# Two-layer streaming encoder on one core: five changes of order, and the sum A21 + A11 made by VectorE instead of an adding DMA

## The chip, the cores and the metric

The kernel runs on one core of a Trainium2 chip. The metric is the device time of one execution in microseconds (us). PE is TensorE's matmul side, DVE is VectorE, ACT is ScalarE, POOL is GpSimd, SP is SyncE, which issues most DMAs. Times below are of the kernel before.

## The reference

A trunk of two layers over 512 tokens of width 1024, fp32. Each layer is a SwiGLU FFN, a mixer, and a second FFN, each behind an RMS norm and added to the residual:

```python
x = x + 0.5 * swiglu_ffn(rms_norm(x, ffn1_norm[l]), ffn1_w_gate_up[l], ffn1_w_down[l])
x = x + mixer(rms_norm(x, mix_norm[l]))     # layer 0: windowed attention, layer 1: latent attention
x = x + 0.5 * swiglu_ffn(rms_norm(x, ffn2_norm[l]), ffn2_w_gate_up[l], ffn2_w_down[l])

def swiglu_ffn(x, w_gate_up, w_down):       # D_MODEL 1024, D_FF 2816
    g, u = jnp.split(x @ w_gate_up, 2, axis=-1)
    return (jax.nn.silu(g) * u) @ w_down
```

After the second layer comes a last RMS norm.

## The kernel before

**Stages.** The four FFNs are called f0 to f3. They run at about 19 to 361, 525 to 854, 886 to 1215 and 1460 to 1798 us; the first mixer lies between f0 and f1, the second between f2 and f3. The residual is kept transposed (xT: features on partitions, tokens along the row).

**An FFN.** Weights and activations are each split into a high and a low float32r part, and a product of two such pairs is three matmuls (high x high, high x low, low x high). An FFN is cut into 30 units (`UNITS`): gate units 0 to 9, down units 10 to 13, gate 14 to 21, down 22 to 25, gate 26 to 29. The block products of a unit are combined in the manner of Strassen: seven products of half the token count instead of eight, each 12 matmuls of 128x128 by 128x256, so 84 matmuls per unit. The products take their weights from six fills per unit, named FA (1024 columns), FB, FU, FC, FD and FE (512 each). Some are plain blocks of the weight and some are sums of blocks. A fill is made in two steps: ACT copies the high part (`high_fill`, L909), and DVE subtracts it from the source, which is the low part (`low_fill`, L1250). Gate units at the start of an FFN and down units at the start of their group also need sums of activation blocks, made on DVE in three steps (`mix`, L1258 to L1266) and split in the same way (L921 on ACT; L1271, L1276 and L1281 on DVE). Units 3, 5, 7, 9, 14, 17, 19 and 21 also carry such a mix for the down units to come.

**Sums of weights.** A unit's loads go to a chain buffer (`work`), to a buffer called single (block A21) and to a plain buffer (A11 and others, three in rotation, all in `r_all`). POOL makes the sums by DMAs that add while they write: `link` (L793), three per unit on the chain, each waiting for the fill before it, and `join` (L802), one per unit, which adds A11 into single for the fill FE. POOL's queue goes, per unit u: link(u), link(u+1), link(u+2), join(u+2).

**The evacuations.** PSUM results are read by ACT and DVE. In a gate unit DVE reads them at L1521, L1455, L1464 and L1492, multiplies by the norm's factor at L1443 and L1449, and by the silu of the gate at L1484; ACT makes the silu (L1004). Semaphores e_1 to e_7 tell PE that a bank has been read. In a down unit the result is added to the residual by `x_added` (L1430).

**Beginnings.** Unit 0 of an FFN isn't cut that way: `plain_tile` (L1922) makes its gate half (F) and its up half (T) as direct products over four pairs of feature blocks: F0 to F3 for the gate half, T0 to T3 for the up half, 12 matmuls each. `sums` (L1998) are the matmuls with ones that finish the sum of squares of the norm; POOL takes the power (L778) and the result is spread to all partitions by `spread`. In f0 the squares come from xT: eight on ACT (L945), seven additions on DVE (L1298).

**Ends.** In the last two units DVE and ACT have, beside their fills, the split of the last rows of the down weight (`low`, L1231 and L1237; high: L880 and L884), loaded by SP's `load`. Behind f0 and f2 SP also loads the rotary tables (L702, 128x1536 f32) for the mixer. At the end of f3 DVE transposes the residual back to tokens (L1425, 32x32 blocks), then follows the last norm, token tile by token tile.

**Order.** Every engine's program is written out by hand, so each engine does its work in the order of the code, and waits where a semaphore is not yet there.

Of the kernel before, what the change touches and what calls it, by code (L numbers as in the profile page):

```python
# [7 lines left out]
F32 = mybir.dt.float32  # L8
# [5 lines left out]
P = 128  # L14
# [118 lines left out]
CHAIN, SINGLE = 4, 3  # L133
A_21 = slice(3 * S, 4 * S)
# [45 lines left out]
COMBINED = combined()  # L180

# [150 lines left out]
def build(nc, x, gains, weights, a_sinks, consts, out):  # L332
# [3 lines left out]
    with ExitStack() as ctx:  # L336
# [73 lines left out]
        x_sum = view(8 * S, 4, HN)  # L410
        g_0 = [view(10 * S + i * HN, HN) for i in range(2)]
# [51 lines left out]
        single_sum = [sem(f"single_sum{i}") for i in range(SINGLE)]  # L463
# [85 lines left out]
        block = ctx.enter_context(nc.Block())  # L549

# [59 lines left out]
        def _(sp):  # L610
# [60 lines left out]
            def load(n, src):  # L671
                f, i = segment(n), n - SEG_AT[segment(n)]
                if n >= N_LAST and i < SLOTS:
                    for u in (NU - 3, NU - 2, NU - 1):
                        sp.wait_ge(chain_sum[(NU * f + u) % CHAIN], chain_count(f, u, 3))
                    for kind, u in (((FC, NU - 2),), ((FC, NU - 2), (FA, NU - 1)), ((FC, NU - 1),), ((FC, NU - 3),))[i]:
                        sp.wait_ge(fill_lo, fill_count(f, kind, u))
# [5 lines left out]
                w = r_raw if n >= N_LAST else w_raw  # L683
                dst = kv_raw(w, slot(n)).rearrange("p (k m) -> p k m", k=KKV) if m == KV_COLS else w[:, slot(n), 0:k, 0:m]
                sp.dma_start(dst, src).then_inc(raw_in[slot(n)], 16)

            def ffn(f, rows, part):
                for u in range(NU):
                    load_unit(f, u)
                    if f == FFNS - 1 and u == 4:  # L690
                        sp.wait_ge(acc_done, 6 * (KD - 1) + KKV - 1 + KQ - 1)
# [76 lines left out]
        def _(pool):  # L768
# [27 lines left out]
            def join(f, u):  # L796

                if u >= NU:
                    return
                pool.wait_ge(single_in[u % SINGLE], single_count(f, u))  # L800
                pool.wait_ge(plain_in[(u + 2) % 3], unit_count(f, u))
                pool.dma_start(single[u % SINGLE], plain[(u + 2) % 3][:, 0:S], accum_op=ALU.add  # L802
                               ).then_inc(single_sum[u % SINGLE], 16)

# [52 lines left out]
        def _(act):  # L857
# [1471 lines left out]
```

## Time and profile before

| | |
|---|---|
| median of 3 runs | 1839.78 us (1836.69 to 1848.03) |
| the profiled execution | 1842.45 us, span 1840.6 |
| PE busy | 1740.8 us (95%) |
| DVE busy | 1419.5 us (77%) |
| ACT busy | 954.6 us (52%) |
| POOL busy | 435.2 us (24%) |

The profile is of one execution. A row of the timeline gives the start, the shown duration and the idle time before, with what ended it. Matmuls overlap in an engine that takes the next before the last is done, so a row of 0.28 us does not mean that the next must wait that long; the distance of two starts is what counts. The same holds, less strongly, for DVE. PE at the higher of its two clock levels (2.4 GHz) is shown with a granted clock of 1.00, and mixtures with the lower one (1.2 GHz) lie between.

### The profile page before, as it was taken

Reading aid. Unit: us, or ns where it says so; the run is one execution under the profiler, and the core shown is the slowest. Engines: PE = TensorE matmul, PEld = TensorE weight load, DVE = VectorE, ACT = ScalarE, POOL = GpSimd, SP = SyncE. Lnnn points to the kernel's source line nnn. Section 1 sums busy time; section 2 is a strip of 40 time slices with the busy share of each in tenths; the row PEclk is TensorE's granted clock in tenths of the full one; section 3 lists DMA queues with packets and bytes.
Section 4 is the critical chain, followed back from the end, with each engine's and each line's share of the span. In section 5 each row is a group of like instructions: output and inputs, shape, how many; then the busy total and the mean of one; then the engine's idle time right before and its main releaser. Section 6 shows DMA issues by size and latency. Waiting matters only on the chain. (4 is left out here: it accounts for less than half of the span.)

```text
span 1840.6 us, 35232 instructions
## 1 busy us (share of the span) xinstructions
PE 1740.8 (95%) x12937; PEld 1627.3 (88%) x12937; DVE 1419.5 (77%) x2776; ACT 954.6 (52%) x1892; POOL 435.2 (24%) x495
## 2 busy tenths in 40 slices
PE   6899999899989999999999999989999899999987
PEld 6899999877879999998899999977867699999986
DVE  6887887667768878877788788756897678778778
ACT  4564654446646545545555455544465555455442
POOL 1333333101013333331233333300000033333310
PEclk9999999899989999999999999999999999999999
DMA  6899999443339999995599999844112389999951
GB/s 191 187 232 230 229 218 241 120 115 91 101 98 220 228 234 219 229 246 159 114 212 228 242 226 223 182 118 127 30 40 61 106 212 221 236 236 223 230 134 57
DMA packets 187081, 324.22 MB, mean 176 GB/s; under 512 B 24545, under 2 KB 58526, under 8 KB 186910
## 3 DMA queue, kind: packets, MB, share of 16 engines
q0 software_dynamic: 66816, 121.66, 38.7%
q1 hardware_dynamic: 118528, 198.55, 33.9%
q8 instruction: 105, 1.72, 0.4%
q10 hardware_dynamic: 1566, 1.74, 0.3%
q14 instruction: 66, 0.54, 0.1%
HBM read 193.70 MB, written 2.10 MB: 106 GB/s over the span
## 5 line engine op out<-in xcount | busy, mean ns | idle before, releaser
L1916 PE MATMUL bank<-h_all,w_all 128*128 128x256 f32 x2352 | 675.3, 287 | 46.2 <-DVE w_all L1250 18.1
L1917 PE MATMUL bank<-h_all,w_all 128*128 128x256 f32 x2352 | 669.5, 285 | 0.0
L1918 PE MATMUL bank<-h_all,w_all 128*128 128x256 f32 x2352 | 669.3, 285 | 0.0
L793 POOL DMA_DIRECT2D work<-r_all x348 | 305.1, 977 | 1012.1 <-DVE w_all L1250 644.6
L1916 PEld LDWEIGHTS bank<-h_all,w_all 128*128 128x128 f32 x2352 | 454.9, 193 | 57.2 <-DVE w_all L1250 38.6
L1918 PEld LDWEIGHTS bank<-h_all,w_all 128*128 128x128 f32 x2352 | 455.4, 194 | 0.0
L1917 PEld LDWEIGHTS bank<-h_all,w_all 128*128 128x128 f32 x2352 | 455.4, 194 | 0.0
L1250 DVE TENSOR_TENSOR w_all<-work,w_all 128x512 fp32r<-128x512 f32 x352 | 235.9, 688 | 132.8 <-ACT w_all L909 131.2
L1250 DVE TENSOR_TENSOR w_all<-r_all,w_all 128x512 fp32r<-128x512 f32 (+1 forms) x356 | 299.6, 864 | 13.3 <-ACT w_all L909 12.1
L909 ACT ACTIVATE w_all<-r_all 128x512 fp32r<-128x512 f32 (+1 forms) x356 | 266.8, 768 | 67.5 <-PE bank L1918 50.9
L909 ACT ACTIVATE w_all<-work 128x512 fp32r<-128x512 f32 x352 | 212.3, 623 | 155.3 <-DMA work<-r_all 112.9
L1916 PE MATMUL bank<-y_all,w_all 128*128 128x256 f32 x896 | 255.0, 285 | 10.2 <-DVE w_all L1250 9.2
L1917 PE MATMUL bank<-y_all,w_all 128*128 128x256 f32 x896 | 253.5, 283 | 0.0
L1918 PE MATMUL bank<-y_all,w_all 128*128 128x256 f32 x896 | 253.4, 283 | 0.0
L1004 ACT ACTIVATE work<-work 128x256 f32<-128x256 f32 x168 | 69.8, 415 | 319.6 <-DVE work L1443 319.6
L1916 PEld LDWEIGHTS bank<-y_all,w_all 128*128 128x128 f32 x896 | 171.8, 192 | 13.6 <-DVE w_all L1250 10.6
L1917 PEld LDWEIGHTS bank<-y_all,w_all 128*128 128x128 f32 x896 | 171.9, 192 | 0.0
L1918 PEld LDWEIGHTS bank<-y_all,w_all 128*128 128x128 f32 x896 | 171.9, 192 | 0.0
L802 POOL DMA_DIRECT2D r_all<-r_all x116 | 103.1, 889 | 113.1 <-issue 113.0
L1430 DVE SCALAR_TENSOR_TENSOR xT<-bank,xT 128x256 f32<-128x256 f32 x224 | 91.4, 420 | 47.2 <-PE bank L1918 45.8
L1869 PE MATMUL bank<-y_all,w_all 128*128 128x512 f32 x272 | 107.1, 394 | 0.0
L1870 PE MATMUL bank<-y_all,w_all 128*128 128x512 f32 x272 | 106.1, 390 | 0.0
(212 smaller groups left out, 2624.9 us busy)
## 6 DMA issues: line engine op xcount, KB each, us to landing
work<-r_all POOLq DMA_DIRECT2D x348, 256.0 KB, 5.2
r_all<-ffn_gu SPq DMA_DIRECT2D x88, 512.0 KB, 5.5
r_all<-ffn_gu SPq DMA_DIRECT2D x172, 256.0 KB, 5.8
r_all<-r_all POOLq DMA_DIRECT2D x116, 256.0 KB, 7.2
work<-ffn_gu SPq DMA_DIRECT2D x88, 256.0 KB, 6.3
r_all<-ffn_d SPq DMA_DIRECT2D x64, 256.0 KB, 5.6
r_all<-ffn_d SPq DMA_DIRECT2D x32, 512.0 KB, 5.5
x_f<-ffn_e SPq DMA_DIRECT2D x24, 384.0 KB, 3.6
```

The source lines that it names most:

```text
L793: pool.dma_start(chain[g % CHAIN], plain[(u + 2) % 3][:, part * S:(part + 1) * S], accum_op=ALU.add).then_inc(chain_sum[g % CHAIN], 16)
L802: pool.dma_start(single[u % SINGLE], plain[(u + 2) % 3][:, 0:S], accum_op=ALU.add).then_inc(single_sum[u % SINGLE], 16)
L909: a.activation(hi, src, ACT.Copy).then_inc(fill_hi, 1)
L1004: a.activation(buf, buf, ACT.Silu).then_inc(silu_done, 1)
L1250: v.tensor_tensor(lo, src, hi.bitcast(F32), ALU.subtract).then_inc(fill_lo, 1)
L1430: return v.scalar_tensor_tensor(at, src, -0.5 if c < PAIRED else 0.5, at, ALU.mult, ALU.add)
L1869: t.matmul(b[:, :], wh, hi[:, c, :], start=c == 0, stop=False)
L1870: t.matmul(b[:, :], wh, lo[:, c, :], start=False, stop=False)
L1916: t.matmul(o, wh, xh, start=c == 0 and not on, stop=False, skip_group_check=on)
L1917: t.matmul(o, wh, xl, start=False, stop=False, skip_group_check=on)
L1918: last = t.matmul(o, wl, xh, start=False, stop=c == PAIRED - 1, skip_group_check=on)
```

## The change

1. **single_add.** The join is gone from POOL. DVE makes the sum A21 + A11 itself, with one addition of 128x512 per unit (29 per FFN, 116 in all), behind the low fill FA of the unit before. ACT's high fill FE waits for it instead of for the DMA.
2. **Beginnings.** `plain_tile` is split into `plain_pair`. In f1 to f3 the order is F0, T0, F1, T1, F2, T2, F3, sums, T3 instead of F0 to F3, sums, T0 to T3; in f0 it is F0, F1, T0, F2, T1, T2, F3, T3. In unit 1, product 2 goes before the spread in f1 to f3, and half of product 6 goes before it in f0.
3. **Squares of the first norm.** In f0 the sums of squares come from x in token layout, four squares of 1024 columns on ACT with an accumulator, in place of eight squares on ACT, seven additions on DVE and four matmuls. The mixes of f0 get a second buffer, and the fills and mixes of DVE and ACT are set in another order.
4. **The tables** of f0 and f2 are loaded behind the first four loads of the next weights instead of ahead of them.
5. **f3's first four loads** of the last down rows go to other slots (`R_AT`), and each waits for one low fill instead of one or two fills and three chains.
6. **Openings.** In the first down unit of each group the first `x_added` goes ahead of the low fill FU.

The core of the diff:

```diff
+R_AT = (3, 0, 1, 2)
+PLAIN_ORDER = [(c, up) for c in range(PAIRED) for up in (False, True)]
+PLAIN_START = [(0, False), (1, False), (0, True), (2, False), (1, True), (2, True), (3, False), (3, True)]
@@ SP
                 if n >= N_LAST and i < SLOTS:
-                    for u in (NU - 3, NU - 2, NU - 1):
-                        sp.wait_ge(chain_sum[(NU * f + u) % CHAIN], chain_count(f, u, 3))
-                    for kind, u in (((FC, NU - 2),), ((FC, NU - 2), (FA, NU - 1)), ((FC, NU - 1),), ((FC, NU - 3),))[i]:
-                        sp.wait_ge(fill_lo, fill_count(f, kind, u))
+                    kind, u = ((FD, NU - 3), (FD, NU - 2), (FE, NU - 1), (FD, NU - 1))[i]
+                    sp.wait_ge(fill_lo, fill_count(f, kind, u))
...
-                if part is not None:
-                    sp.wait_ge(fill_lo, fill_count(f, FE, NU - 1))
-                    sp.dma_start(tables[:, part * S:3 * S], consts[:, P + part * S:]).then_inc(t_in, 16)
                 for j in range(KD):
                     load(n + j, rows[PERM[j] if part is None else j].rearrange("p (k m) -> p k m", m=P))
+                    if part is not None and j == SLOTS - 1:
+                        sp.wait_ge(fill_lo, fill_count(f, FE, NU - 1))
+                        sp.dma_start(tables[:, part * S:3 * S], consts[:, P + part * S:]).then_inc(t_in, 16)
@@ POOL: ffn
                 link(f, 1, 0)
-                join(f, 1)
...
                     link(f, u + 2, 0)
-                    join(f, u + 2)
@@ ACT: high_fill, begin
                 elif kind == FE:
-                    act.wait_ge(single_sum[u % SINGLE], single_count(f, u))
+                    act.wait_ge(single_sum, order_of(f, u) + 1)
...
                     high_fill(f, FA, 1)
-                    for q in range(PAIRED - 1):
+                    token_squares()
+                    for q in range(PAIRED):
+                        if q == 2:
+                            high_fill(f, FB, 1)
                         high_mixed(h_mix, combine_count(f, q, False), q)
+            def token_squares():
+                for q in range(4):
+                    act.wait_ge(x_in[q], 32 if q in (0, 2) else 16)
+                for i in range(TT):
+                    last = a.activation(square_out[i], x_tok[:, i, :], ACT.Square, accum_out=sm[:, 0, 0, i:i + 1])
+                last.then_inc(misc_full, 1)
@@ DVE
+            def single_add(f, u):
+                if u >= NU:
+                    return
+                dve.wait_ge(single_in[u % SINGLE], single_count(f, u))
+                dve.wait_ge(plain_in[(u + 2) % 3], unit_count(f, u))
+                at = single[u % SINGLE]
+                v.tensor_tensor(at, at, plain[(u + 2) % 3][:, 0:S], ALU.add).then_inc(single_sum, 1)
@@ DVE: begin, f == 0
                     low_fill(f, FU, 1)
-                    low_fill(f, FA, 1)
                     pair_mix(f, 0)
-                    low_mixed(h_mix, combine_count(f, 0, False), 0)
-                rms_values(m, D, first)
+                    pair_mix(f, 1)
+                    rms_values(m, D, first_sums, sm[:, 0, 0, :])
+                    low_fill(f, FB, 1)
...
@@ DVE: ffn
+                    opening = not gate and UNITS[u - 1][0] == "G"
+                    if opening:
+                        dve.wait_ge(prod_done, product_count(f, 1, u))
+                        x_added(UNITS[u][2], 0, b).then_inc(e_1, 1)
                     low_fill(f, FU, u + 1)
...
                     low_fill(f, FA, u + 1)
+                    single_add(f, u + 1)
@@ PE: ffn
-                plain_tile(f, False)
-                if f > 0:
-                    sums(m, KD)
-                plain_tile(f, True)
+                for c, up in PLAIN_START if f == 0 else PLAIN_ORDER:
+                    if f > 0 and c == PAIRED - 1 and up:
+                        sums(m, KD)
+                    plain_pair(f, c, up)
                 if f > 0:
                     pe.wait_ge(evac_done, ready)
-                else:
-                    sums(m, KD)
                 product(f, 1, 1)
+                product(f, 2, 1)
                 if f > 0:
                     spread(m + 1)
-                product(f, 2, 1)
+                product(f, 6, 1, (0, 2))
                 if f == 0:
                     spread(m + 1)
-                for q in (6, 5, 7):
+                product(f, 6, 1, (2, PAIRED))
+                for q in (5, 7):
                     product(f, q, 1)
```

What DVE has to do in a settled gate unit of the first FFN, before. The line L1521 reads the gate's PSUM bank, L1449, L1443 and L1484 are steps of norm and silu, L1250 the low fills, and the 128x1024 one is FA of the next unit:

```order
L1521 TENSOR_TENSOR work<-bank,work 128x256
L1449 TENSOR_TENSOR work<-work,r_x 128x256
L1484 TENSOR_TENSOR work<-work 128x256
L1443 TENSOR_TENSOR work<-work,r_x 128x256
L1250 TENSOR_TENSOR w_all<-r_all,w_all 128x512
L1250 TENSOR_TENSOR w_all<-r_all,w_all 128x1024
L1449 TENSOR_TENSOR work<-work,r_x 128x256
L1455 TENSOR_TENSOR work<-bank,work 128x256
L1250 TENSOR_TENSOR w_all<-r_all,w_all 128x512
```

And the same place of the changed kernel, where L1553 is the line that was L1521, L1477, L1471 and L1512 are those that were L1449, L1443 and L1484, L1257 is the low fill and L1266 is single_add:

```order
L1553 TENSOR_TENSOR work<-bank,work 128x256
L1477 TENSOR_TENSOR work<-work,r_x 128x256
L1512 TENSOR_TENSOR work<-work 128x256
L1471 TENSOR_TENSOR work<-work,r_x 128x256
L1257 TENSOR_TENSOR w_all<-r_all,w_all 128x512
L1257 TENSOR_TENSOR w_all<-r_all,w_all 128x1024
L1266 TENSOR_TENSOR r_all<-r_all 128x512
L1477 TENSOR_TENSOR work<-work,r_x 128x256
L1483 TENSOR_TENSOR work<-bank,work 128x256
L1257 TENSOR_TENSOR w_all<-r_all,w_all 128x512
```

One addition of 128x512 has come in behind FA's low fill; the rest of the unit stands behind it as before.

SP at the end of the first FFN, before, with the semaphores that each row waits for. The last four loads of unit weights come first, L702 is the tables, and x_f<-ffn_e are the loads of the last down rows:

```order
L629 DMA work<-ffn_gu 128x512 [waits fill_lo]
L642 DMA r_all<-ffn_gu 128x512 [waits fill_lo]
L652 DMA r_all<-ffn_gu 128x1024 [waits chain_sum2,fill_lo]
L653 DMA r_all<-ffn_gu 128x512
L702 DMA r_all<-consts 128x1536 [waits fill_lo]
L685 DMA x_f<-ffn_e 128x768 [waits prod_done] x4
L685 DMA x_f<-ffn_e 128x768 [waits split_done] x4
L685 DMA x_f<-a_in 128x8x128 [waits split_done] x7
```

And in the changed kernel, where L715 is the tables and L696 the loads:

```order
L638 DMA work<-ffn_gu 128x512 [waits fill_lo]
L651 DMA r_all<-ffn_gu 128x512 [waits fill_lo]
L661 DMA r_all<-ffn_gu 128x1024 [waits chain_sum2,fill_lo]
L662 DMA r_all<-ffn_gu 128x512
L696 DMA x_f<-ffn_e 128x768 [waits prod_done] x4
L715 DMA r_all<-consts 128x1536 [waits fill_lo]
L696 DMA x_f<-ffn_e 128x768 [waits split_done] x4
L696 DMA x_f<-a_in 128x8x128 [waits split_done] x7
```

The tables have moved behind the first four loads, which wait for a product of PE, and stay ahead of the next four, which wait for the split of the first ones.

SP at the end of the last FFN, before. L685 loads the last down rows, L761 and L763 write the output:

```order
L652 DMA r_all<-ffn_gu 128x1024 [waits chain_sum0,fill_lo]
L653 DMA r_all<-ffn_gu 128x512
L685 DMA r_all<-ffn_rows 128x1024 [waits chain_sum3,fill_lo,chain_sum2,chain_sum1]
L685 DMA r_all<-ffn_rows 128x1024 [waits fill_lo,chain_sum3,chain_sum2,chain_sum1]
L685 DMA r_all<-ffn_rows 128x1024 [waits chain_sum3,fill_lo,chain_sum2,chain_sum1] x2
L685 DMA r_all<-ffn_rows 128x1024 [waits split_done] x2
L761 DMA out<-r_all 128x1024 [waits tok_out] x3
```

And in the changed kernel, with L696 for L685 and L772 for L761:

```order
L661 DMA r_all<-ffn_gu 128x1024 [waits chain_sum0,fill_lo]
L662 DMA r_all<-ffn_gu 128x512
L696 DMA r_all<-ffn_rows 128x1024 [waits fill_lo] x4
L696 DMA r_all<-ffn_rows 128x1024 [waits split_done] x2
L772 DMA out<-r_all 128x1024 [waits tok_out] x3
```

The waits for the chains are gone, and each of the first four loads waits for a count of low fills alone.

## Rows read from the trace of the kernel before

**Rows 1.** Page, busy time of each engine, its share, instructions.
```profile
PE 1740.8 (95%) x12937; PEld 1627.3 (88%) x12937; DVE 1419.5 (77%) x2776; ACT 954.6 (52%) x1892; POOL 435.2 (24%) x495
```

**Rows 2.** Waits of PE, longest group: total us, times, longest us.
```profile
PE bank L1916 <- DVE w_all L1250: 27.4, 33, 9.6
```

**Rows 3.** Timeline of PE, settled gate unit: start us, us, engine, line, [idle <-releaser].
```profile
602.41 0.28 PE L1917 MATMUL bank<-h_all,w_all 128*128 128x256 f32 x1
602.53 0.28 PE L1918 MATMUL bank<-h_all,w_all 128*128 128x256 f32 x1
602.95 0.35 PE L1916 MATMUL bank<-h_all,w_all 128*128 128x256 f32 x1
```

**Rows 4.** Timeline of DVE over the same pair of gate units.
```profile
591.52 0.42 DVE L1492 TENSOR_TENSOR work<-bank,work 128x256 f32<-128x256 f32 x1
...
596.26 0.69 DVE L1258 TENSOR_TENSOR work<-work 128x512 f32<-128x512 f32 x1
596.86 0.42 DVE L1449 TENSOR_TENSOR work<-work,r_x 128x256 f32<-128x256 f32 x1
...
600.19 0.42 DVE L1443 TENSOR_TENSOR work<-work,r_x 128x256 f32<-128x256 f32 x1
601.62 0.69 DVE L1250 TENSOR_TENSOR w_all<-work,w_all 128x512 fp32r<-128x512 f32 x1 [1.01 <-ACT w_all L909]
...
612.48 0.42 DVE L1492 TENSOR_TENSOR work<-bank,work 128x256 f32<-128x256 f32 x1
```

**Rows 5.** Timeline of DVE, gate unit 3 of the second FFN.
```profile
572.10 0.42 DVE L1521 TENSOR_TENSOR work<-bank,work 128x256 f32<-128x256 f32 x1 [0.65 <-PE bank L1918]
```

**Rows 6.** Groups of DVE by line: count, busy us, mean ns, idle before, releaser.
```profile
L1430 DVE SCALAR_TENSOR_TENSOR xT<-bank,xT 128x256 f32<-128x256 f32 x224 | 91.4, 420 | 47.2 <-PE bank L1918 45.8
```

**Rows 7.** Groups of POOL by line, the join.
```profile
L802 POOL DMA_DIRECT2D r_all<-r_all x116 | 103.1, 889 | 113.1 <-issue 113.0
```

**Rows 8.** Windows: PE, PEld, DVE, ACT, POOL busy, PEclk, DMA share, GB/s; gate run.
```profile
555.00:643.00 88.00, 85.80 (x705) 84.63 (x704) 75.33 (x143) 50.69 (x100) 28.86 (x33) 1.00 0.96 223
```

**Rows 9.** Windows of 13 us at the ends of the first three FFNs.
```profile
349.00:362.00 13.00, 8.30 (x38) 7.97 (x39) 8.09 (x16) 5.87 (x11) 0.00 (x0) 0.62 0.39 140
848.00:861.00 13.00, 12.28 (x75) 10.88 (x74) 9.02 (x17) 5.09 (x9) 0.00 (x0) 1.00 0.26 81
1204.00:1217.00 13.00, 7.94 (x47) 7.39 (x46) 8.80 (x18) 5.89 (x12) 0.00 (x0) 0.87 0.46 151
```

**Rows 10.** Timeline, ends of the first (ACT, PE) and third FFN (PE).
```profile
349.51 0.84 ACT L884 ACTIVATE w_all<-x_f 128x768 fp32r<-128x768 f32 x1 [8.01 <-DMA x_f<-ffn_e]
...
351.59 0.36 PE L1916 MATMUL bank<-h_all,w_all 128*128 128x256 f32 x1 [3.83 <-ACT work L1037]
...
356.19 0.55 PE L1916 MATMUL bank<-h_all,w_all 128*128 128x256 f32 x1 [2.10 <-ACT work L1057]
...
1206.64 0.36 PE L1916 MATMUL bank<-h_all,w_all 128*128 128x256 f32 x1 [2.12 <-ACT work L1037]
...
1211.24 0.36 PE L1916 MATMUL bank<-h_all,w_all 128*128 128x256 f32 x1 [2.94 <-ACT work L1057]
```

**Rows 11.** Timeline, end of the last FFN, ACT and DVE.
```profile
1784.98 1.06 ACT L880 ACTIVATE w_all<-r_all 128x1024 fp32r<-128x1024 f32 x1 [10.01 <-DMA r_all<-ffn_rows]
...
1786.07 1.23 DVE L1231 TENSOR_TENSOR w_all<-r_all,w_all 128x1024 fp32r<-128x1024 f32 x1 [6.31 <-ACT w_all L880]
...
1807.20 10.11 DVE L1425 STREAM_TRANSPOSE x_f<-xT 32x1024 f32<-32x1024 f32 x8
```

**Rows 12.** Timeline, beginnings of the first and the second FFN, PE and ACT.
```profile
50.45 0.57 PE L1916 MATMUL bank<-h_all,w_all 128*128 128x256 f32 x1 [9.58 <-DVE w_all L1250]
...
537.38 0.55 PE L1943 MATMUL bank<-h_all,w_all 128*128 128x256 f32 x1 [6.43 <-DVE y_all L1276]
...
549.70 0.63 ACT L909 ACTIVATE w_all<-work 128x512 fp32r<-128x512 f32 x1 [4.98 <-DMA work<-r_all]
```

**Rows 13.** Timeline of DVE, first down unit of the second FFN.
```profile
652.21 0.42 DVE L1430 SCALAR_TENSOR_TENSOR xT<-bank,xT 128x256 f32<-128x256 f32 x1
```

More of the change, by code:

```diff
@@ L549, in build, with sum_of @@
         block = ctx.enter_context(nc.Block())
+        def sum_of(k):
+            return x_sum_2 if k in (2, 4) else x_sum
         def product_w(q, u, c, low):
@@ L879, in high @@
                         act.wait_ge(prod_done, len(PRODUCTS) * FFNS)
-                    last = a.activation(slab(w_hi, h_hi, n), kv_raw(r_raw, sl), ACT.Copy)
+                    last = a.activation(slab(w_hi, h_hi, n), kv_raw(r_raw, R_AT[sl]), ACT.Copy)
                 elif m == KV_COLS:
@@ L1523, in ffn @@
                         c0 = UNITS[u][2]
-                        dve.wait_ge(prod_done, product_count(f, 1, u))
-                        x_added(c0, 0, b).then_inc(e_1, 1)
+                        if not opening:
+                            dve.wait_ge(prod_done, product_count(f, 1, u))
+                            x_added(c0, 0, b).then_inc(e_1, 1)
                     if u > 2 and UNITS[u - 2][0] == "G":
@@ L1626, in _ @@
             pair_split(0, PAIRED - 1)
-            for k in range(KD):
-                added(k == 0)
             dve.wait_ge(ready0, 4)
@@ L1928, in plain_tile @@
                 places = ((1, 1), (2, 0)) if up else ((0, 0), (0, 1))
-                for c in range(PAIRED):
-                    if not up:
-                        pe.wait_ge(direct_lo, combine_count(f, c, False))
-                        pe.wait_ge(early_lo, PAIRED * f + c + 1)
-                    for e, (i, j) in enumerate(places):
-                        wh, wl = (w_all[:, i, low, j * S + c * P:j * S + (c + 1) * P] for low in range(2))
-                        for half in range(2):
-                            o = b[:, half * HN:(half + 1) * HN]
-                            if half and not e:
-                                xh, xl = early[:, c, 0, :], early[:, c, 1, :]
-                            else:
-                                d = D_B11 if not e else (D_B22 if half else D_B21)
-                                xh, xl = h_mix[:, d, c, 0, :], h_mix[:, d, c, 1, :]
-                            first, end = c == 0 and not e and not half, c == PAIRED - 1 and e == 1
-                            t.matmul(o, wh, xh, start=first, stop=False, skip_group_check=half == 1)
-                            t.matmul(o, wh, xl, start=False, stop=False, skip_group_check=half == 1)
-                            last = t.matmul(o, wl, xh, start=False, stop=end, skip_group_check=half == 1)
-                        if c == PAIRED - 1 and (e or up):
-                            last.then_inc(prod_done, 1)
@@ new lines, in plain_pair @@
+                if not up:
+                    pe.wait_ge(direct_lo, combine_count(f, c, False))
+                    pe.wait_ge(early_lo, PAIRED * f + c + 1)
+                for e, (i, j) in enumerate(places):
+                    wh, wl = (w_all[:, i, low, j * S + c * P:j * S + (c + 1) * P] for low in range(2))
+                    for half in range(2):
+                        o = b[:, half * HN:(half + 1) * HN]
+                        if half and not e:
+                            xh, xl = early[:, c, 0, :], early[:, c, 1, :]
+                        else:
+                            d = D_B11 if not e else (D_B22 if half else D_B21)
+                            xh, xl = h_mix[:, d, c, 0, :], h_mix[:, d, c, 1, :]
+                        first, end = c == 0 and not e and not half, c == PAIRED - 1 and e == 1
+                        t.matmul(o, wh, xh, start=first, stop=False, skip_group_check=half == 1)
+                        t.matmul(o, wh, xl, start=False, stop=False, skip_group_check=half == 1)
+                        last = t.matmul(o, wl, xh, start=False, stop=end, skip_group_check=half == 1)
+                    if c == PAIRED - 1 and (e or up):
+                        last.then_inc(prod_done, 1)
```

83 lines of the change are left out of this document (44 added, 39 removed).

## The prediction

> **What bounds the kernel now.** I read the page's busy times first, then the waits of TensorE (PE), then timelines of one settled gate unit and of the beginning and end of each FFN, and last the DMA rows. PE is busy 95% of the span and VectorE (DVE) 77% [rows 1]: at first sight a PE-bound kernel. PE's longest sum of waits is 27.4 us, in 33 waits for a low fill of DVE [rows 2]: small, and mostly at stage borders.
>
> The settled gate units say something else. Matmuls follow each other every 0.12 us, so the 168 of two units need 20.16 us; but here and there one starts late, as at 602.95, 0.42 after the one before [rows 3]. Such a stall hardly shows as a wait, since a matmul's shown end lies 0.28 after its start. DVE gives the period: its step L1492 comes at 591.52 and again at 612.48, 20.96 us for the pair [rows 4]. Within that pair DVE never waits for PE. Its idle is two times about 1.0 before L1250, released by ScalarE's (ACT's) high fill L909, and a little before L1281. The 1.01 at 601.62 [rows 4] is a round trip of DVE's own: L1443 at 600.19 gives the gate value, ACT makes its silu and then the next high fill, and DVE's low fill waits for that. So in this stage DVE with its ACT round trips sets the pace, and PE loses 0.8 us per pair. The last time in the first gate run that DVE waits for PE is in unit 3, at 572.10 [rows 5]; the second gate run does the same in its unit 17. In the down units DVE waits for PE (45.8 us in all before L1430 [rows 6]), and there its work is covered.
>
> **single_add on DVE.** 29 additions of 128x512 per FFN are new on DVE, 116 in all. The trace has the same shape, L1258: shown 0.69, but the next DVE instruction starts 0.60 after it, at 596.86 after 596.26 [rows 4]. I take 0.60, the step between starts. Where DVE sets the pace and its idle hangs on DVE itself, each add costs its 0.60 in full: it stands after the FA low fill and ahead of L1443, so the silu, the FD high fill and all that follows move with it. These are the adds in units 3 to 9 and 17 to 21, and the one in the first down unit behind each run: 7 + 5 + 2 = 14 per FFN, 56 x 0.60 = 33.6 us. In the last FFN's tail, where DVE also transposes the residual, 3 more: 1.8. The add also brings DVE two waits, for its two loads, with all of DVE's unit queued behind them. I cost them at nothing: POOL's join, issued a unit earlier, never waited for those loads (its idle is issue, 113.0 of 113.1 [rows 7]). ACT's FE high fill now waits for DVE instead of the DMA, for an add made one unit ahead. The other 57 adds lie where DVE waits for PE, and cost nothing while that wait lasts (without it, 57 x 0.60 = 34 us more). **Cost 35.4**; from 30.6, if the 8 adds in the down units are covered after all, to 59 x 0.69 = 40.7, if each takes its shown length.
>
> The Trainium skill, page "VectorE: DVE Perf Modes", section "The TRN2 errata", prices a lone fp32 tensor_tensor at (N+151)/0.96, 691 ns for 512 columns. By that price, an estimate, the 59 adds would cost 40.8. The shown length of the row agrees with it; the step between starts is shorter, and it is the step that a queue of DVE work pays.
>
> **The joins that leave GpSimd (POOL).** 116 adding DMAs leave POOL's queue, where each took 0.89 [rows 7], so a chain link queued behind one is issued sooner. In the gate units the DMA engines are busy to 0.96 [rows 8]. But DVE sets the pace there, and a transfer that lands sooner helps only what waits for one: the stalls of PE or DVE behind a late adding DMA, by my count of the gaps about 7 us over the four FFNs. **Gain 4** (0 to 7).
>
> **The ends of the FFNs.** Before, the table load of 768 KB is issued ahead of the four loads of the last down rows (f0 and f2), and in f3 the first four loads wait for three chains each. In 13 us at the end PE makes 38 matmuls in f0 and 47 in f2, against 75 in f1, which loads no tables; the granted clock is 0.62, 0.87 and 1.00 [rows 9]. In f0 ACT's L884 waits 8.01 for the loads, and PE shows gaps of 3.83 and 2.10 [rows 10]; 32 matmuls behind them, by the timeline, come at 0.214 instead of 0.12: 3.0 us. Together 8.9, less the 0.7 that f1's PE lacks of its 13 us (12.28 busy [rows 9]): 8.2. In f2 gaps of 2.12 and 2.94 [rows 10] and 15 matmuls at 0.214 (1.4): 6.5, less 0.7, 5.8. The tables now come behind those four loads, and are read only in the mixer's rotations, after its first projections. In f3 each load now waits for one fill alone and goes to a slot that this fill has freed. There ACT waits 10.01 for the load, DVE 6.31 for ACT; behind that DVE is nearly solid up to its eight transposes at 1807.20 [rows 11], after which the token tail ends the program. What DVE gains there the end gains: 6.3. **Gain 20** (14 to 21; the lower end if f3's loads come only half as much sooner and f0's clock still falls).
>
> **The beginnings.** In f1 PE waits 6.43 at 537.38 for the last hidden pair [rows 12]; the three up-pairs that now stand ahead of it have their weights by then, so some 4 us of matmuls move into the gap. But unit 1 is then held by a high fill, ACT's at 549.70, which waits 4.98 for an adding DMA [rows 12]; POOL issues that DMA behind its power, which hangs on PE's sums. The sums come about 1 us sooner and the DMA has less beside it: 2 us (0.5 to 4). f2 alike, 2. In f3 the same fill is already the bound: -0.3 (-2 to 1). In f0 PE waits 9.58 at 50.45 for unit 1's fill [rows 12]. The token squares take seven additions from DVE, but FA's high fill overwrites a weight that product 2 reads, and with the pair F3 put seventh that product ends about 3 us later; the four mixes follow it: 0 (-2 to 3). **Gain 3.7** (-3 to 8).
>
> **The openings.** In the first down unit the first x_added now goes ahead of the FU low fill. The third one, at 652.21 [rows 13], on which product 7 waits, stays where it is, with DVE busy without a break before it. What product 6 gains, product 7 waits for: 0 (up to 8 x 0.6 = 4.8, if product 7 is not held).
>
> **The sum.** Against the profiled execution, 1842.45 (span 1840.6 and 1.85 around it): 35.4 - 4 - 20 - 3.7 = +7.7, so 1850. That execution lies 0.15% above the median of the three runs, 1839.78; against the median the forecast is 1847.
>
> **The rivals.** (a) The adds are hidden. DVE is idle 23% of the span [rows 1], and an add could fall into the two idles of 1.0 per pair. Then only the gains stand, 4 + 20 + 3.7 = 27.7: 1842.45 - 27.7 = 1815, 1812 against the median. Against it: the add stands ahead of the work that the idle waits for, in DVE's own order, so it moves the idle and does not fill it. Chance 0.05. The Trainium skill, "Perfetto Trace Analysis", section "Identifying the Most-Contended Engine", goes by occupancy; by that rule PE is the engine to relieve, DVE has room, and the time would be that of (a). The period of [rows 4] speaks against it here.
>
> (b) Transfers set the gate units, and the join's 256 KB per unit is what they have too much. The share of 0.96 [rows 8] speaks for it; that no DVE row of the pair waits for a DMA, against. Each of the 24 settled pairs then falls to PE's 20.16, since DVE's work (20.96 - 2.3 idle + 1.2) fits into it: 1842.45 - 24 x 0.8 - 23.7 = 1800, 1797 against the median. Chance 0.03.
>
> (c) The other side: PE's clock falls in the settled pairs. Their stall grows from 0.8 to 2.0 us. A gap of 3.83 in f0 stands before slow matmuls, and so does the 2.94 in f2; the 2.12 in f2 [rows 10] does not. If a stall near 3 us gathers in one place and a dozen matmuls of each of 24 pairs run at the lower level (1.2 GHz), a pair loses 12 x 0.094 = 1.1, all together 27: 1850 + 27 = 1877, 1874 against the median. [...] Against it: each unit has its own add, so the pair's 2.0 comes in two pieces at least. Chance 0.05. Beside it stands the forecast's own bad end (cost 41, ends 14, nothing else gained: 1842.45 + 27 = 1869), with 0.10.
>
> **How the numbers follow.** The forecast's case has 0.77. Its bounds are a cost of 31 to 41 and gains of 11 to 36; these don't meet all at one end, so I take 1836 to 1862 against the median, with (a) and (b) below it and the clock and half of the bad end above. About 1% is what a measurement of this kernel can tell from no change. Faster by over 1%, under 1821, is (a) and (b): 0.08. Slower by over 1%, above 1858, is (c) and the bad end: 0.15. Within 1%: 0.77.
>
> **What would show it.** Right: L1492's step returns after about 22.2 us in a settled pair instead of 20.96, and the 1.0 before the FD low fill is unchanged. At the ends of f0 and f2 the granted clock is near 1.00 and over 60 matmuls stand in the 13 us; in f3 DVE's wait of 6.31 is gone. In f1 the wait of 6.43 is shorter by the up-pairs, and unit 1's high fill still waits for the adding DMA. Wrong: a settled pair of 21 us with the adds in it would say that DVE had room (a); one near 20.2, that transfers had set the pace (b); a granted clock under 0.95 inside the gate units, (c).

## The result, and the profile after

| | before | after |
|---|---|---|
| median, 10 runs each | 1840.71 us | 1853.33 us |
| lowest to highest | 1836.69 to 1848.03 | 1850.76 to 1856.73 |
| span of the profiled execution | 1840.6 | 1850.0 |

The ratio is 1.0065, with a 95% interval of 1.0051 to 1.0080. The changed kernel is slower by 9 to 15 us: inside the range, within the 1% that was called no change, and 6 us above the forecast of 1847.

The page's busy times of the changed kernel, beside [rows 1]:

```profile
PE 1738.1 (94%) x12929; PEld 1622.7 (88%) x12929; DVE 1477.9 (80%) x2885; ACT 951.6 (51%) x1892; POOL 335.7 (18%) x379
```

DVE has 58 us more and POOL 100 less. The 116 additions are 79.3 us of shown time, and seven additions of the first norm are gone.

The timeline of DVE in the changed kernel, over the pair of gate units that [rows 4] shows for before (L1520 is the step that was L1492, L1257 the low fill, L1266 single_add):

```profile
591.08 0.42 DVE L1520 TENSOR_TENSOR work<-bank,work 128x256 f32<-128x256 f32 x1
...
595.81 0.68 DVE L1266 TENSOR_TENSOR r_all<-r_all 128x512 f32<-128x512 f32 x1
...
601.77 0.69 DVE L1257 TENSOR_TENSOR w_all<-work,w_all 128x512 fp32r<-128x512 f32 x1 [1.00 <-ACT w_all L909]
...
603.86 0.42 DVE L1520 TENSOR_TENSOR work<-bank,work 128x256 f32<-128x256 f32 x1
...
612.60 0.69 DVE L1257 TENSOR_TENSOR w_all<-work,w_all 128x512 fp32r<-128x512 f32 x1 [1.00 <-ACT w_all L909]
...
613.21 0.42 DVE L1520 TENSOR_TENSOR work<-bank,work 128x256 f32<-128x256 f32 x1
```

The pair now takes 613.21 - 591.08 = 22.13 us instead of 20.96. The add is there once per unit. The idle ahead of the low fill at 601.77 and at 612.60 is 1.00, as before: the add moved it and did not fill it.

Windows of the changed kernel: PE, PEld, DVE, ACT and POOL busy, granted clock, DMA share, GB/s. The first is the gate run of [rows 8], the others are 13 us at the ends of f0, f1 and f2, as in [rows 9] (placed to end 0.8 us behind the last product in f0):

```profile
555.00:643.00 88.00, 84.40 (x691) 83.27 (x690) 76.94 (x146) 48.10 (x96) 21.98 (x25) 1.00 0.82 195
...
346.30:359.30 13.00, 12.29 (x100) 12.03 (x99) 10.50 (x23) 6.99 (x14) 0.89 (x1) 1.00 0.49 143
...
853.40:866.40 13.00, 12.29 (x75) 10.88 (x74) 9.11 (x17) 5.09 (x9) 0.00 (x0) 1.00 0.24 77
...
1209.10:1222.10 13.00, 12.29 (x97) 11.88 (x96) 10.09 (x21) 6.27 (x12) 0.87 (x1) 1.00 0.37 102
```

At the ends of f0 and f2 PE is busy 12.29 of 13 us, as in f1, at a granted clock of 1.00; it was 0.62 and 0.87. At the end of f3 DVE's step of [rows 11] that waited 6.31 us for ACT (L1231, now L1238) starts its first time without a wait, and its longest wait there is this one:

```profile
1801.30 1.22 DVE L1238 TENSOR_TENSOR w_all<-r_all,w_all 128x1024 fp32r<-128x1024 f32 x1 [0.26 <-ACT w_all L880]
```

In the gate run PE makes 691 matmuls in 88 us instead of 705, at a clock that is still 1.00, and the DMA share is 0.82 instead of 0.96.

PE's waits in the changed kernel (total us, times, longest), where [rows 2] had 27.4 us as the largest:

```profile
PE bank L1948 <- ACT work L1068: 28.3, 32, 1.8
...
PE bank L1948 <- DVE w_all L1257: 28.0, 39, 7.3
...
PE bank L1975 <- DVE w_all L1257: 11.1, 3, 5.1
```

Of the first group's 32 waits, 28 are stalls of the gate units that DVE paces, the longest 1.8; the other four are one of 0.71 at the end of each FFN. Before, the same step of ACT (then L1057) ended 15 waits, 14.2 us in all, the gaps at the ends among them: most stalls of the settled units were too short to show. The third group are three waits of up to 5.1 for a low fill ahead of the plain pairs, at the beginnings of f1 to f3.

Where the time went, by stages, worked out from the starts of rows in two profiled executions of each kernel ("units" runs from the first to the last row of L1521 or L1553 in an FFN, "ends" from there to the last product, with the token tail, "beginnings" from the first plain pair to the first such row):

| us | before | before, again | after | after, again | change of the means | forecast |
|---|---|---|---|---|---|---|
| units, 4 FFNs | 1162.8 | 1160.5 | 1193.4 | 1193.3 | +31.7 | +35.4 - 4 |
| ends and tail | 109.6 | 108.8 | 88.7 | 88.9 | -20.4 | -20 |
| beginnings f1 to f3 | 75.8 | 75.8 | 75.1 | 76.0 | -0.2 | -3.7 |
| start and beginning f0 | 51.5 | 51.5 | 50.0 | 51.0 | -1.0 | 0 |
| first mixer | 164.1 | 166.2 | 166.0 | 166.0 | +0.8 | 0 |
| rest | 276.8 | 276.8 | 276.7 | 276.8 | 0 | 0 |

### The profile page after: what moved, and what is told of

Read it like the earlier page. It is cut to its first block and busy times, and to the rows that moved or that the text cites. A ratio compares the mean times of both kernels' runs of the same rounds, so it can differ in the third digit from the quotient of the medians.

```text
span 1850.0 us, 35191 instructions
## 1 busy us (share of the span) xinstructions
PE 1738.1 (94%) x12929; PEld 1622.7 (88%) x12929; DVE 1477.9 (80%) x2885; ACT 951.6 (51%) x1892; POOL 335.7 (18%) x379
## 3 DMA queue, kind: packets, MB, share of 16 engines
q0 software_dynamic: 50112, 91.25, 30.7%
## 5 line engine op out<-in xcount | busy, mean ns | idle before, releaser
L1948 PE MATMUL bank<-h_all,w_all 128*128 128x256 f32 x2352 | 675.7, 287 | 59.5 <-ACT work L1068 28.3
L1948 PEld LDWEIGHTS bank<-h_all,w_all 128*128 128x128 f32 x2352 | 455.8, 194 | 71.6 <-DVE w_all L1257 51.5
L909 ACT ACTIVATE w_all<-r_all 128x512 fp32r<-128x512 f32 (+1 forms) x356 | 268.0, 770 | 114.3 <-PE bank L1950 82.3
L1257 DVE TENSOR_TENSOR w_all<-work,w_all 128x512 fp32r<-128x512 f32 x352 | 233.7, 686 | 103.0 <-ACT w_all L909 102.3
L1257 DVE TENSOR_TENSOR w_all<-r_all,w_all 128x512 fp32r<-128x512 f32 (+1 forms) x356 | 299.8, 863 | 14.2 <-ACT w_all L909 12.1
L1948 PE MATMUL bank<-y_all,w_all 128*128 128x256 f32 x896 | 255.5, 285 | 19.3 <-DVE w_all L1257 15.0
L909 ACT ACTIVATE w_all<-work 128x512 fp32r<-128x512 f32 x352 | 208.6, 621 | 93.6 <-PE bank L1950 54.2
L1948 PEld LDWEIGHTS bank<-y_all,w_all 128*128 128x128 f32 x896 | 171.7, 192 | 23.7 <-DVE w_all L1257 17.7
L1901 PE MATMUL bank<-y_all,w_all 128*128 128x512 f32 x272 | 106.9, 393 | 0.0
L1903 PE MATMUL bank<-y_all,w_all 128*128 128x512 f32 x272 | 106.0, 390 | 0.0
L1902 PE MATMUL bank<-y_all,w_all 128*128 128x512 f32 x272 | 105.9, 389 | 0.0
```

The lines of the kernel that those rows point to most:

```text
L909: a.activation(hi, src, ACT.Copy).then_inc(fill_hi, 1)
L1257: v.tensor_tensor(lo, src, hi.bitcast(F32), ALU.subtract).then_inc(fill_lo, 1)
L1901: t.matmul(b[:, :], wh, hi[:, c, :], start=c == 0, stop=False)
L1902: t.matmul(b[:, :], wh, lo[:, c, :], start=False, stop=False)
L1903: last = t.matmul(b[:, :], wl, hi[:, c, :], start=False, stop=c == k - 1)
L1948: t.matmul(o, wh, xh, start=c == 0 and not on, stop=False, skip_group_check=on)
```

## The experiments

In all of them the time is the median, and the ratio is to the kernel before on the same chip. Four are about the terms of the sum.

**e1_join: the changed kernel with POOL's adding DMA again.**

```diff
                     low_fill(f, FA, u + 1)
-                    single_add(f, u + 1)
@@ POOL
                     link(f, u + 2, 0)
+                    join(f, u + 2)
```

> The changed kernel with the sums A21 + A11 made by POOL's adding DMAs again; all changes of order stay. Theory (DVE sets the pace of the settled gate units, so 59 additions cost 0.60 us each, less some 4 us of DMA stalls): the settled pair is back at 20.96 us and the time falls by 31 us, from 1853 to about 1822, ratio to before 0.990. Rival (the additions are hidden, and the changes of order cost the 12 us): the time stays at 1853 or rises by the DMA stalls to about 1857.

Measured: 1824.08, ratio 0.9915 (0.9898 to 0.9932). The single edit is worth 29 us, and the changes of order by themselves are a gain of 17. The settled pair of f1 is back at 20.95 us. The rival of hidden additions falls.

**e2_add_only: the kernel before with single_add alone.** The edit is the same the other way round.

> The kernel before with the one edit that DVE makes the sum A21 + A11, right behind the low fill FA, and POOL's join is gone. Theory: +35 for the additions, -4 for the DMAs: about 1872, ratio 1.017, settled pair 22.2 us. Rival (hidden additions): 1837 to 1841, pair 20.96. The sum of this run's and the last run's differences should give the whole change, +12.

Measured: 1874.29, ratio 1.0188 (1.0173 to 1.0203): +33.0. The rows of L1521 (one per gate unit) show where it goes. From one to the next in the settled units, 40 steps in the four FFNs, the step is longer than in the first profile of before by 0.58 to 0.61 in 33; in the rest the kernel before had a stall there that is now shorter. Over a run of down units, which is five steps of a unit, it is longer by 1.20 or 1.21 in five of the eight, which is the price of two additions, and by less in the other three. From unit 14 to 17, gate units that PE paces at 10.08 us each, the difference is 0.00. The differences of the two runs, +33.0 and -17.2, add up to +15.8, where the whole change is +12.6; the 3 us between stay open.

**e4_ends_only: the kernel before with the two edits at the ends.** The one for the tables is shown; the other is `R_AT` with its single waits, as in the changed kernel.

```diff
 for j in range(KD):
     load(n + j, ...)
+    if part is not None and j == SLOTS - 1:
+        sp.wait_ge(fill_lo, fill_count(f, FE, NU - 1))
+        sp.dma_start(tables[...], consts[...])
```

> The kernel before with the two edits at the FFN ends alone: the tables behind the first four loads (f0, f2), and the last FFN's first four loads to other slots with one wait each. Theory: f0 gains 8.2, f2 5.8, f3 6.3, together 20: about 1820, ratio 0.989. Rival (the loads or the mixer behind them take it back): under 10 us gained, ratio 0.995 or more.

Measured: 1824.55, ratio 0.9914 (0.9886 to 0.9942), -16.7. The ends are 88.7 us in its profile, as in the changed kernel, against 108.8 and 109.6: 20 to 21 gained there. The medians of both kernels move by a few us, so 16.7 and 20 don't contradict each other.

**e3_add_in_idle: the changed kernel, with the addition at another place of DVE's program.**

```diff
                     low_fill(f, FA, u + 1)
-                    single_add(f, u + 1)
...
+                    single_add(f, u + 1)
                     low_fill(f, FD, u)
```

> The changed kernel with DVE's addition for the next unit moved from behind the low fill FA to just ahead of the low fill FD, where DVE waits about 1.0 us for ACT's high fill in each unit. Nothing else is changed. Theory (an add ahead of the work that the idle hangs on moves the idle; one inside the idle fills it): the 0.60 of each unit is free, the idle shrinks from 1.0 to 0.4, the settled pair is back at 20.96, and the time falls by 31 to 35 us, to 1818 to 1822, ratio 0.989. Rival (every instruction more on DVE costs its time, wherever it stands): pair 22.2, time 1853.

Measured: 1822.31, ratio 0.9904 (0.9889 to 0.9919). The same 116 additions, moved by a few rows, cost nothing that shows. DVE's timeline of this kernel, same lines as above:

```profile
593.30 0.68 DVE L1266 TENSOR_TENSOR r_all<-r_all 128x512 f32<-128x512 f32 x1
...
594.39 0.69 DVE L1257 TENSOR_TENSOR w_all<-work,w_all 128x512 fp32r<-128x512 f32 x1 [0.41 <-ACT w_all L909]
...
596.48 0.42 DVE L1520 TENSOR_TENSOR work<-bank,work 128x256 f32<-128x256 f32 x1
...
604.63 0.69 DVE L1257 TENSOR_TENSOR w_all<-work,w_all 128x512 fp32r<-128x512 f32 x1 [0.40 <-ACT w_all L909]
...
617.42 0.42 DVE L1520 TENSOR_TENSOR work<-bank,work 128x256 f32<-128x256 f32 x1
```

The add at 593.30 now lies where DVE waited, and the wait ahead of the low fill is 0.41 instead of 1.00. The pair takes 617.42 - 596.48 = 20.94, as in the kernel before.

**e8_two_in_idle: e3_add_in_idle with a second addition beside the first.**

```diff
-                at = single[u % SINGLE]
+                at, of = single[u % SINGLE], plain[(u + 2) % 3][:, 0:S]
+                if 4 <= u <= 25:
+                    v.tensor_tensor(acc[:, :], of, of, ALU.add)
                 v.tensor_tensor(at, at, plain[(u + 2) % 3][:, 0:S], ALU.add).then_inc(single_sum, 1)
```

> The kernel with the addition in DVE's idle, and in units 3 to 24 of each FFN a second addition of 128x512 right ahead of it, into a buffer that nobody reads there. The first addition has left 0.40 of the idle of 1.0 per unit. Theory: the second overshoots by 0.60 - 0.40 = 0.20 in each of the 14 settled units per FFN, 56 x 0.20 = 11 us: 1833. Rival (an instruction more costs its 0.60 in every settled unit): 56 x 0.60 = 34, 1856. Rival (DVE has the room that its occupancy shows): 1822.

Measured: 1823.59, ratio 0.9897 (0.9875 to 0.9918), and in the profile 3 us more in the units than in e3_add_in_idle, where 11 were expected. DVE's timeline of this kernel (L1267 is the second addition, L1268 the sum, L1257 the low fill FD, L1301 the next step of a mix):

```profile
593.08 0.68 DVE L1267 TENSOR_TENSOR acc<-r_all 128x512 f32<-128x512 f32 x1
...
593.68 0.68 DVE L1268 TENSOR_TENSOR r_all<-r_all 128x512 f32<-128x512 f32 x1
...
594.29 0.68 DVE L1257 TENSOR_TENSOR w_all<-work,w_all 128x512 fp32r<-128x512 f32 x1
...
595.12 1.22 DVE L1301 TENSOR_TENSOR y_all<-work,y_all 128x1024 fp32r<-128x1024 f32 x1
```

The low fill starts at 594.29, without any wait. In e3_add_in_idle it started 594.39 - 593.30 = 1.09 behind the sum, in a queue of DVE it starts 0.60 behind it (594.29 - 593.68 = 0.61). So the room left was 0.49 and not the 0.41 that is shown, since a shown wait is counted from a shown end that lies 0.08 behind the step. The second add overshoots by 0.11. In units with a mix L1301, which waits for ACT anyway, takes that up too: from unit to unit the difference to e3_add_in_idle is 0.10 in every second one. The expected overshoot of 0.20 in each unit was wrong in size, and the time lies at the rival's 1822 and not at 1833.

Three are about the beginnings of f1 to f3, where the prediction's gain is missing.

The rows of the changed kernel at its new waits (end of f0, then the beginning of f1; L1948 is a unit's product, L1975 a plain pair, L789 the power, L909 a high fill):

```profile
355.71 0.36 PE L1948 MATMUL bank<-h_all,w_all 128*128 128x256 f32 x1 [0.71 <-ACT work L1068]
...
531.20 0.55 PE L1975 MATMUL bank<-h_all,w_all 128*128 128x256 f32 x1 [5.05 <-DVE w_all L1257]
...
542.97 1.94 POOL L789 TENSOR_TENSOR st<-st,mhalf 128x4 f32<-128x4 f32 x1 [2.56 <-DVE st L1336]
...
550.43 0.63 ACT L909 ACTIVATE w_all<-work 128x512 fp32r<-128x512 f32 x1 [4.01 <-DMA work<-r_all]
...
551.43 0.35 PE L1948 MATMUL bank<-h_all,w_all 128*128 128x256 f32 x1 [2.64 <-issue]
```

At the end of f0 a gap of 0.71 is left. In f1 PE stops for 5.05 at 531.20: that is T0, in second place, waiting for the low fill FC, while F1 and F2 behind it are ready. The next 18 matmuls come at 0.21, and F3, whose inputs DVE finished at 536.43, has to wait until PE has worked off T0 to T2, F1 and F2. So the power stands at 542.97. In the kernel before, whose f1 began 0.8 us later, it stood at 542.07 (there L778):

```profile
542.07 1.94 POOL L778 TENSOR_TENSOR st<-st,mhalf 128x4 f32<-128x4 f32 x1 [0.94 <-DVE st L1318]
```

Counted from the start of f1, the power comes 18.4 us behind it instead of 16.7 (18.9 and 16.3 in the second profiles). The high fill of unit 2 waits for its adding DMA to 550.43 (before: 549.70 [rows 12]), and PE for 2.64 behind it.

**e9_old_plain: e3_add_in_idle with the old order of the plain pairs.**

```diff
-PLAIN_ORDER = [(c, up) for c in range(PAIRED) for up in (False, True)]
+PLAIN_ORDER = [(c, up) for up in (False, True) for c in range(PAIRED)]
...
-                    if f > 0 and c == PAIRED - 1 and up:
+                    if f > 0 and c == 0 and up:
                         sums(m, KD)
```

> The kernel with the addition in DVE's idle, and in f1 to f3 the plain pairs in the order of before (F0 to F3, sums, T0 to T3) instead of the changed kernel's. The prediction's step: the changed order gains 2 in f1 and 2 in f2 and loses 0.3 in f3, so the old order costs about 4 us against add_in_idle: 1826. Theory after the first runs (the new order stops PE for 5 us at T0, the clock falls and the sums come late, which takes back what the filled gap gives): the beginnings are the same within 1 us each, 1822.

Measured: 1820.69, ratio 0.9881 (0.9859 to 0.9903): no worse than e3_add_in_idle, where the prediction's step asked for 4 us more. The three beginnings are 76.2 us, against 76.7. In f1 the old gap is back in its full length, and costs as much as the new one:

```profile
529.68 0.55 PE L1975 MATMUL bank<-h_all,w_all 128*128 128x256 f32 x1 [6.43 <-DVE y_all L1294]
```

**e6_ups_late: e3_add_in_idle with the up-pairs behind F2.**

```diff
-PLAIN_ORDER = [(c, up) for c in range(PAIRED) for up in (False, True)]
+PLAIN_ORDER = [(c, up) for up in (False, True) for c in range(PAIRED - 1)] + [(PAIRED - 1, False), (PAIRED - 1, True)]
```

> The kernel with the addition in DVE's idle, and in f1 to f3 the plain pairs in the order F0, F1, F2, T0, T1, T2, F3, sums, T3 instead of F0, T0, F1, T1, F2, T2, F3, sums, T3. Theory (T0 in second place stops PE for 5 us until FC's low fill, while F1 and F2 are ready, the clock falls, and F3 and the sums come later than before): the gap of 5.05 falls to some 2 us in f1 and f3, the sums come 2 us sooner, and the adding DMA behind the power with them: 1.5 to 2.5 us in f1 and f3, about 1 in f2, together 5: 1817. Rival (the last hidden pair F3 sets the sums anyway, and the order of the pairs ahead of it is nothing): 1822.

Measured: 1811.90, ratio 0.9835 (0.9815 to 0.9855). The beginnings fall from 76.7 to 68.6 us. The gaps of PE in this kernel's f1, in the same place (T0, F3, unit 1's products):

```profile
521.25 0.35 PE L1975 MATMUL bank<-h_all,w_all 128*128 128x256 f32 x1 [1.05 <-DVE w_all L1257]
...
526.63 0.36 PE L1975 MATMUL bank<-h_all,w_all 128*128 128x256 f32 x1 [0.85 <-DVE y_all L1294]
...
532.20 0.36 PE L1948 MATMUL bank<-h_all,w_all 128*128 128x256 f32 x1 [1.57 <-issue]
...
538.53 0.36 PE L1948 MATMUL bank<-h_all,w_all 128*128 128x256 f32 x1 [2.80 <-issue]
```

The one gap of 5 to 6 us has become 1.05 and 0.85, and the matmuls behind all four gaps come at 0.12. The gap of 2.80 ahead of product 6 stays.

**e5_link_first and e7_both: POOL's chain link of unit 2 ahead of the power, in e3_add_in_idle and in e6_ups_late.**

```diff
-                    if u == 0:
-                        power(m)
                     link(f, u + 2, 0)
+                    if u == 0:
+                        power(m)
```

> The kernel with the addition in DVE's idle (add_in_idle), and on POOL the chain link of unit 2 issued ahead of the power of the norm instead of behind it. Theory (the beginnings of f1 to f3 are held by the high fill FU of unit 2, which waits for the adding DMA that POOL issues only behind the power): the link leaves 3 to 4 us sooner, PE's gap of 2.6 to 2.9 us ahead of unit 1's product 6 closes, three beginnings gain 2.6 each, 8 us: 1814. Rival (something else is due at the same time, the norm's power or FB's fill): under 1 us per beginning, 1820 or more.

> Both edits, the link ahead of the power and the order F0, F1, F2, T0, T1, T2, F3, sums, T3. Theory: the two add up only in part, since the link no longer hangs on the sums: 8 to 11 us below add_in_idle, 1811 to 1814. Rival: no better than the better of the two.

Measured: e5_link_first 1827.00 (ratio 0.9916, 0.9894 to 0.9937), e7_both 1816.22 (0.9862, 0.9838 to 0.9886). So e5_link_first is no gain on e3_add_in_idle, where 8 us were expected, and e7_both is 4 us slower than e6_ups_late. The beginnings do fall, to 66.4 and to 62.1 us: the high fill of unit 2 did hold them. But the units behind take more back: 1178.4 us in e5_link_first instead of 1161.0, all of it from unit 1 to unit 2 of f1 to f3 (5.2 to 6.7 each). In e5_link_first, f1 (PE ahead of product 6, then ACT):

```profile
546.40 0.35 PE L1948 MATMUL bank<-h_all,w_all 128*128 128x256 f32 x1 [1.00 <-DVE w_all L1257]
...
555.31 0.63 ACT L909 ACTIVATE w_all<-work 128x512 fp32r<-128x512 f32 x1 [5.15 <-DMA work<-r_all]
```

PE's gap ahead of product 6 has gone down to 1.00, and ACT then waits 5.15 for the next adding DMA. That DMA is issued at 548.55, 30.4 us behind the start of f1, as in e3_add_in_idle (30.7), so it does not come sooner with the rest; and it lands 6.7 us after its issue instead of 3.3. In e5_link_first three loads of SP are issued from 0.3 ahead of it to 1.1 behind it, in e3_add_in_idle from 1.9 to 3.1 behind it. That they are what makes it slow was not tested.

**e10_squares_first: e6_ups_late with f0's token squares ahead of the fill FA.** ACT of the changed kernel at the beginning of f0, the fill FA (L909) and the last square (L1003):

```profile
30.64 1.06 ACT L909 ACTIVATE w_all<-r_all 128x1024 fp32r<-128x1024 f32 x1 [6.32 <-PE bank L1977]
...
34.72 1.04 ACT L1003 ACTIVATE x_f<-x_tok 128x1024 f32<-128x1024 f32 x1
```

The fill waits 6.32 for PE's product 2 of unit 0, and the squares stand behind it.

```diff
-                    high_fill(f, FA, 1)
                     token_squares()
+                    high_fill(f, FA, 1)
```

> The kernel ups_late (addition in DVE's idle, order F0, F1, F2, T0, T1, T2, F3, sums, T3 in f1 to f3), with ACT's token squares of f0 ahead of the high fill FA of unit 1 instead of behind it. Theory (FA's fill waits 6.3 us for product 2 of unit 0, and ACT is idle in that time; the squares of 4.2 us fit into it, and the four mixes and unit 1's fills behind them come 4 us sooner): the beginning of f0 falls from 31.7 to about 27.6, the time from 1812 to 1808. Rival (the mixes on DVE, or x in token layout, come no sooner): under 1 us.

Measured: 1808.03, ratio 0.9811 (0.9788 to 0.9833). The beginning of f0 falls from 31.7 to 29.1 us: 2.6 of the 4 expected. The same rows in this kernel:

```profile
28.02 1.05 ACT L1003 ACTIVATE x_f<-x_tok 128x1024 f32<-128x1024 f32 x1
...
32.93 1.06 ACT L909 ACTIVATE w_all<-r_all 128x1024 fp32r<-128x1024 f32 x1 [3.78 <-PE bank L1977]
```

The squares end ahead of the fill, which still waits 3.78 for PE. It starts at 32.93, later than in the changed kernel, because PE begins f0 0.7 us later and is slower at first: from 22 to 25 us the granted clock is 0.50 and PE makes 14 matmuls, against 1.00 and 25 in the changed kernel. What made the clock fall there is not shown. This is the fastest kernel of the series, though its interval overlaps with that of e6_ups_late.

**before_again and after_again.**

> The kernel before once more, for a second profile: how far each stage moves from one execution to the next without any change. Theory: the settled units and the ends repeat within 0.1 us; the prologue, the first mixer and the beginnings, which wait for DMAs, move by 1 to 2 us. The beginning of f3, 25.3 us in the first profile and 26.7 to 27.8 in the kernels with other edits, should come out near 27 if the first profile was an early one, and near 25.3 if the edits cost it.

> The changed kernel once more, for a second profile beside the second one of before on the same chip. Theory: gate and down units, and ends, as in the first profile within 0.5 us each; the first mixer within 2 us of the one of before.

Measured: 1841.33 and 1853.72. The stage table above holds both. The beginning of f3 is 27.83 in the second profile of before and was 25.28 in the first; that of f1 was 27.81 and is now 25.24. The sum of the three is the same to 0.1. The long and the short beginnings differ in the clock. Behind the gap of 6.43 or 6.44, which all four have, matmuls come at 0.21; in the 4 us from 16 us behind the start on, the granted clock is still 0.50, with 19 matmuls, in the two of 27.8, and 1.00, with 35, in the two of 25.2 and 25.3. The first mixer moves by 2.1 us in the kernel before, so the 1.9 by which it was longer in the first comparison is no effect of the change. The units of before differ by 2.3 us between the two, and those of after by 0.1.

## Why the prediction was right or wrong

**single_add on DVE: right.** 35.4 less 4 was forecast for the units, 31.7 was measured in the profiles; taking the one edit out of the changed kernel gave 29, and putting it alone into the one before 33. The price is the step between starts: 0.60 per unit in the settled units, two of the five additions over a run of down units, and 0.00 in the gate units that PE paces. The shown length (0.69) would have made it 41.

**Rival (a), the room in DVE:** the additions were not hidden where the change puts them, as the prediction argued. What it did not draw from its own argument is that the idle is room for work placed inside it. DVE has some 1.1 us of it per unit (0.60 + 0.49), at one place, and e3_add_in_idle and e8_two_in_idle put one and two additions into it for nothing or little. The rule of the Trainium skill, page "Perfetto Trace Analysis", section "Identifying the Most-Contended Engine", which goes by occupancy, would have forecast (a), and it was right in so far as there was room; at which place of the program 23% of idle can be used, the rows showed.

**The ends: right.** 20 forecast, 20.4 measured: by the first profiles 8.5 in f0 (forecast 8.2), 6.0 in f2 (5.8; 4.9 by the second profiles) and 6.4 in f3 (6.3). The clock at the ends is back at 1.00, as was said.

**The joins that leave POOL: in size as taken.** 35.4 forecast for the adds less 31.7 measured leaves 3.7, and e1_join's units are 3.8 us longer than those of e3_add_in_idle, which differ by who makes the sum. With 2.3 us between two profiles of one kernel, the forecast's 4 is borne out no closer than to 2 or 3 us. That transfers set the pace of the gate units, rival (b), falls: the DMA share went from 0.96 to 0.82 and the settled pair got longer.

**The beginnings: wrong.** The step was that f1's sums come about 1 us sooner, and the adding DMA behind the power with them, "2 us (0.5 to 4). f2 alike, 2". The three beginnings gave 0.2, and in f1 the power, which hangs on the sums, came 1.7 us later (2.6 in the second profiles). The prediction saw that T0 to T2 have their weights by the time of the old gap, and took no account of the order: T0 stands in second place, where its weights are not there yet, so PE stopped 5.05 us there instead of 6.43 at F3, and with five pairs to work off behind the gap it came to F3 and the sums late. e9_old_plain shows no worth of the new order, and e6_ups_late that the idea behind it is worth 8 us with T0 two places later. f2 did come 1.5 us shorter in both profiles, but it is as short (21.0) in e2_add_only, which has the old order. And the forecast took f1 and f3 as different, 2 and -0.3, from a profile in which f1 was a long beginning and f3 a short one; in before_again it is the other way round, so that difference was one of the execution. In f0 the working held (FA's high fill late, behind PE), and 1.0 was gained where 0 was taken.

**The openings: right.** In e3_add_in_idle, which has them, the way from the last settled gate unit over the down units is as long as before to 0.02 us in f0, f2 and f3, and 0.23 shorter in f1. They brought nothing.

**The clock as a rival:** not borne out. The stalls of the settled units are at most 1.8 us, and the granted clock is 1.00 in the settled units of all eight gate runs.

So of the 5 us between the forecast change (+7.7) and the measured one (+12.6 by the medians), 2.5 are the beginnings; the other part is within what two executions differ by, as the profiles of the two kernels differ by 10.9 in the mean.

## What to carry to other kernels

An engine that is busy 77% of the span can still set the pace of a stage, if what it waits for is its own work gone round through another engine. Work added ahead of such a wait costs its full step between starts; the same work put right at the wait is free up to the wait's length, so look for the row with the idle, and put it there. And when work is moved into a gap, check not only that it is ready at the gap's time but that it stands behind everything that is ready earlier: an in-order engine that meets it too soon makes a gap of its own.

## What the runs showed of the hardware

A step between starts in a queue of DVE work is 0.60 us for 128x512 fp32 against 0.68 to 0.69 shown, so a shown idle is 0.08 short: 0.41 shown was 0.49 of room. The Trainium skill, page "VectorE: DVE Perf Modes", section "The TRN2 errata", has 58 + N cycles at 0.96 GHz in its table (for an operation without speed-up, as fp32 tensor_tensor) beside (N+151)/0.96: 594 ns and 691 ns for N = 512, both estimates. By this, the first goes with the step of 0.60 and the second with the shown 0.69.
